# Two running totals per column slice, transfers moved between two queues, and decay products in plain fp32

## What was changed

It makes three edits. The running total of a slice becomes two totals, one for even and one for odd row tiles, so that an add waits for the add before the last instead of the last; the two totals are kept for two slices in turn, and TensorE adds them up in its products with ones. ScalarE's queue starts with two early blocks instead of four, SyncE's sends the others, and SyncE's small row transfers stand after block 3 instead of block 5. The decay products use `ab_raw` and `X_T` in plain fp32 (one product per row tile instead of three), so the split of `ab_raw` goes away, and the wait for the low operands stands before piece 24.

```diff
-EARLY_ACT = 4
+EARLY_ACT = 2
...
-        acc = at("acc", [2, D], 141)
+        acc = at("acc", [2, 2, 2 * HC], 141)
...
-        ab_hi = at("ab_hi", [KT, 16], 195, F32R)
-        ab_lo = at("ab_lo", [KT, 16], 196, F32R)
...
             for n in range(EARLY_ACT, 32):
                 load_early(n)
-                if n == 5:
+                if n == 3:
                     for r in range(1, len(ROW_TILES)):
                         load_rows(r, rows_landed)
...
                 for x in range(2):
                     for j in range(PK):
-                        mm = mul(flat(n)[:, PK * x + j:PK * x + j + 1], acc[:, x, (PK * s + j) * P:(PK * s + j + 1) * P],
-                                 ones[:, 0:1])
+                        for y in range(2):
+                            c0 = HC * x + P * j
+                            mm = nc.tensor.matmul(flat(n)[:, PK * x + j:PK * x + j + 1], acc[:, s % 2, y, c0:c0 + P],
+                                                  ones[:, 0:1], start=y == 0, stop=y == 1)
...
-                pe.wait_ge(gd["ab_hi"], 1)
-                pe.wait_ge(gd["ab_lo"], 1)
-                pe.wait_ge(op_lo, 4)
+                pe.wait_ge(rest_landed, 64)
+                pe.wait_ge(h32_ready, SLICES)
                 n = TILE[("gs", 0, "ab")]
                 tile_free(n)
                 for kt in range(KT):
                     o = flat(n)[0:16, 0:SEQ]
-                    nc.tensor.matmul(o, ab_hi[:, kt], op_a[0][:, kt], start=kt == 0, stop=False)
-                    nc.tensor.matmul(o, ab_hi[:, kt], op_a[1][:, kt], start=False, stop=False)
-                    mm = nc.tensor.matmul(o, ab_lo[:, kt], op_a[0][:, kt], start=False, stop=kt == KT - 1)
+                    mm = nc.tensor.matmul(o, ab_raw[:, kt], X_T[:, kt], start=kt == 0, stop=kt == KT - 1)
...
                     c, k = n // KP, n % KP
+                    if n == EARLY_STEPS:
+                        pe.wait_ge(op_lo, 4)
...
-            act.wait_ge(rest_landed, 64)
-            f(ab_hi[:], ab_raw[:], ACT.Copy, gd["ab_hi"])
             round_early(3)
...
                 for k in range(4):
                     kt = 4 * (n % 4) + k
-                    if kt:
-                        dve.wait_ge(ada_used, 4 * n + k)
-                    add_ada(c_act[:, kt:kt + 1], early_at(n)[:, k], acc[:, :, HC * s:HC * (s + 1)], kt == 0)
+                    if kt >= 2:
+                        dve.wait_ge(ada_used, 4 * n + k - 1)
+                    add_ada(c_act[:, kt:kt + 1], early_at(n)[:, k].rearrange("p x n -> p (x n)"), acc[:, s % 2, kt % 2], kt < 2)
...
-            dve.wait_ge(gd["ab_hi"], 1)
-            tt(ab_lo[:], ab_raw[:], ab_hi[:].bitcast(F32), ALU.subtract, gd["ab_lo"])
             early_low(2)
             early_low(3)
```

## The computation

```python
def first_block(x, c, w_ada, b_ada, pre_mix_norm, ..., w_in, ...):
    ...
    c_act = jax.nn.silu(c)
    for l in range(DEPTH):
        mod = c_act @ w_ada[l] + b_ada[l]              # 2048 x 12288
        sh_m, sc_m, gt_m, sh_f, sc_f, gt_f = jnp.split(mod[:, None, :], N_MOD, axis=-1)
        h = rmsnorm(x, pre_mix_norm[l]) * (1.0 + sc_m) + sh_m
        proj = h @ w_in[l]                             # its last 16 columns: decay and beta of the heads
        o_hg = hgrn2_group(proj[..., :HG_COLS], lb_all[l], hg_norm[l])
        o_gdn = gdn_group(proj[..., HG_COLS:], gdn_conv_w[l], gdn_a_log[l], gdn_dt_bias[l], gdn_norm[l])
        ...
```

## Baseline

| | |
|---|---|
| median of three runs | 2764.79 us (2762.07 to 2766.53) |
| profiled execution: its time / its span | 2772.02 us / 2768.9 us |
| TensorE (PE) busy | 2684.0 us, 97% |
| VectorE (DVE) busy | 1900.8 us, 69% |
| ScalarE (ACT) busy | 1282.7 us, 46% |
| DMA traffic | 578.35 MB, mean 209 GB/s |
| granted TensorE clock, mean | 0.987 of full |
| PE busy / clock, 30 to 60 us | 23.73 of 30 us / 1.00 |
| PE busy / clock, 90 to 120 us | 26.21 of 30 us / 0.89 |
| PE busy / clock, 120 to 150 us | 22.32 of 30 us / 0.83 |
| PE busy / clock, 180 to 220 us | 39.84 of 40 us / 1.00 |

### Its profile

How to read it: one execution, slowest core, us unless ns; L and a number is a source line. 1 busy time by engine, 2 the same in 40 slices (tenths; PEclk the granted TensorE clock), 3 DMA queues, 4 the chain that set the end, 5 groups by cost and what they waited for, 6 DMA issues and landing times.

```text
span 2768.9 us, 37458 instructions
## 1 busy us (share of the span) xinstructions
PE 2684.0 (97%) x13838; PEld 2200.6 (79%) x13838; DVE 1900.8 (69%) x2172; ACT 1282.7 (46%) x1529; POOL 27.4 (1%) x17
## 2 busy tenths in 40 slices
PE   4899999998999999999989999999999999999998
PEld 2368888876888888888868888888888888888887
DVE  5888787988666666666676556555557666666667
ACT  2054453665544444444454544444554444444444
POOL 0000000000000000000000000000000000000000
PEclk9899999999999999999999999999999999999999
DMA  9988778876666676766645456665556666666664
GB/s 347 346 251 248 225 249 249 200 244 228 223 223 213 213 220 205 220 205 221 207 132 175 145 164 194 197 198 191 188 182 188 188 188 189 188 186 188 189 189 160
DMA packets 299097, 578.35 MB, mean 209 GB/s; under 512 B 20187, under 2 KB 53749, under 8 KB 298101
## 3 DMA queue, kind: packets, MB, share of 16 engines
q1 hardware_dynamic: 287972, 558.10, 65.1%
q10 hardware_dynamic: 11024, 18.88, 2.0%
HBM read 574.81 MB, written 2.10 MB: 208 GB/s over the span
## 4 chain that ended last, share of the span: by engine, by line
PE 89%; DVE 5%; DMA 2%; ACT 1%; issue 1%; ACTq 0%; SPq 0%; DVEq 0%
PE bank L488 23%; PE bank L489 23%; PE bank L493 23%; PE bank L503 9%; PE bank L508 4%; PE bank L781 4%; PE bank L778 2%; DVE acc L2028 2%; DMA early<-in_w_ada 2%; PE bank L518 1%; DMA raw<-in_w_in 1%; DVE hg_t L1991 1%; DVE w_lo L478 1%; PE bank L1192 1%; ACT w_hi L473 0%
## 5 line engine op out<-in xcount | busy, mean ns | idle before, releaser
L478 DVE TENSOR_TENSOR w_lo<-raw,w_hi 128x1024 fp32r<-128x1024 f32 x856 | 1043.5, 1226 | 623.6 <-ACT w_hi L473 621.2
L473 ACT ACTIVATE w_hi<-raw 128x1024 fp32r<-128x1024 f32 x856 | 904.9, 1059 | 1167.8 <-PE bank L493 823.6
L488 PE MATMUL bank<-w_hi,op_a 128*128 128x512 f32 x1664 | 665.0, 400 | 1.3 <-issue 1.3
L489 PE MATMUL bank<-w_hi,op_a 128*128 128x512 f32 x1664 | 651.6, 392 | 0.0
L493 PE MATMUL bank<-w_lo,op_a 128*128 128x512 f32 x1664 | 446.8, 390 | 0.0
L488 PEld LDWEIGHTS bank<-w_hi,op_a 128*128 128x128 f32 x1664 | 314.4, 189 | 69.8 <-issue 5.3
L493 PEld LDWEIGHTS bank<-w_lo,op_a 128*128 128x128 f32 x1664 | 313.6, 188 | 66.2
L489 PEld LDWEIGHTS bank<-w_hi,op_a 128*128 128x128 f32 x1664 | 314.6, 189 | 62.8 <-issue 1.0
L488 PE MATMUL bank<-w_hi,hid_hi 128*128 128x512 f32 x832 | 325.2, 391 | 0.0
L489 PE MATMUL bank<-w_hi,hid_lo 128*128 128x512 f32 x832 | 324.0, 389 | 0.0
L503 PE MATMUL bank<-op_a,w_hi 128*128 128x512 f32 x1024 | 258.0, 394 | 1.5 <-DVE op_a L1991 1.5
(11 more groups left out here) (268 smaller groups left out, 2239.9 us busy)
## 6 DMA issues: line engine op xcount, KB each, us to landing
raw<-in_w_ff SPq DMA_DIRECT2D x256, 512.0 KB, 3.8
raw<-in_w_in SPq DMA_DIRECT2D x240, 512.0 KB, 4.7
raw<-in_ffn_w_up SPq DMA_DIRECT2D x176, 512.0 KB, 4.3
ada_raw<-in_w_ada SPq DMA_DIRECT2D x96, 512.0 KB, 6.0
raw<-in_ffn_w_down SPq DMA_DIRECT2D x88, 512.0 KB, 4.7
early<-in_w_ada SPq DMA_DIRECT2D x56, 512.0 KB, 10.7
raw<-in_w_out SPq DMA_DIRECT2D x32, 512.0 KB, 5.3
ada_raw_f<-in_w_ada SPq DMA_DIRECT2D x32, 512.0 KB, 4.8
```

The costliest lines, as they stand in the source:

```text
L473: nc.scalar.activation(w_hi[:, gj % RAW], raw[:, j % RAW], ACT.Copy).then_inc(hi_ready, 1)
L478: nc.vector.tensor_tensor(w_lo[:, gj % RAW], raw[:, j % RAW], w_hi[:, gj % RAW].bitcast(F32), ALU.subtract).then_inc(lo_ready, 1)
L488: nc.tensor.matmul(where[:, t], hi(kt + k, tok), w_hi[:, s, k], start=first and k == 0, stop=False)
L489: nc.tensor.matmul(where[:, t], lo(kt + k, tok), w_hi[:, s, k], start=False, stop=False)
```

## Forecast, written ahead of the run

The first 164 us were taken as bound by transfers, each microsecond there reaching the end. Terms -2.7 + 1 + 2 + 1.4 = +1.7 us, less about 2 us for ScalarE, gave no change that counts: 2764.0 us, range 2756 to 2771.

## Timing with the edit

New time over old: 1.0027, so close to no change.

The changed kernel took 2771.79 us (median of 7, 2769.49 to 2774.86) against 2764.53 us for the kernel before in the same comparison: a ratio of 1.0027, with a 95% interval of 1.0015 to 1.0038, or 7 us slower. A second comparison, further down, gave 1.0017 (1.0006 to 1.0028).

What follows compares the result with a forecast made beforehand.

Steps and rivals of the forecast that it cites:

- decay products: On TensorE between two pieces: plain fp32 was to take 6.9 us where 5.46 us was taken, 1.4 more.
- doubled sums: Each slice's totals need twice the matmuls; on TensorE's path this was charged as twice about 1 us.
- a new hole in the transfers: Near 19 us, SyncE's blocks five and six behind the small row transfers may open a hole; charged 1 us.
- an old hole closed: Transfers at 85 to 93 us: VectorE frees the six block buffers earlier, so the hole should close, 2.1 us gained.
- the last adds: On VectorE, the last block's four adds were to end 0.6 us earlier.
- an earlier start of ScalarE: ScalarE, held 10 us by its last four early transfers, starts earlier once freed of them; say 2 us given back.
- the forecast's own sum: For the first 164 us: -2.7 + 1 + 2 + 1.4 = +1.7 us, before the early ScalarE start.
- the lower clock: Faster rival: earlier starts add up, last totals come 8 us sooner, TensorE loses less clock; about 2758 us, chance 0.24.

Runs made afterwards that it cites:

- A second comparison: The changed kernel timed again with no edit, against the kernel before on the same chip: 2772.19 against 2768.59 us, ratio 1.0017.
- all eleven traces of this study: Before (two), queue edit, decay edit, totals, totals and queues, changed (four), changed with TensorE kept at work; last early block landed at 138.1 to 140.7 us.

## Afterwards

### Why the prediction was wrong

A change within 0.2% was forecast, 2764.0 us; it took 2771.79, beside 2764.53 for the kernel before. The forecast set charges of 4.4 us (decay products 1.4, doubled sums 2, a new hole in the transfers 1) against gains of 4.7 us (an old hole closed 2.1, the last adds 0.6, an earlier start of ScalarE 2). That sum is -0.3 us; the forecast stood 0.8 us below the 2764.79 known then, and the other half microsecond has no step. The charge for the decay products came about as forecast, and most of the gains did not come.

- **Main cause: TensorE's own work behind the last totals, 2.5 us more of it, with next to no gain ahead of it.** This work stands in a row that nothing overlaps: last sums, pieces 20 to 22, decay products, piece 23, and from there TensorE hardly idles to the end. The row took 20.3 and 20.4 us in two traces of the kernel before and 22.9 us in three of four traces of the changed one (24.7 in the other). Put into the kernel before alone, the decay edit made the row 22.1 us: 7.01 instead of 5.46 us for the products in plain fp32, and 0.2 us in the piece behind. The doubled sums add 0.8 us (1.84 instead of 1.05), which makes the 22.9. And the row began no earlier: at 143.0 us in the mean of the four traces, against 142.7 in the two of before. Timed alone, the decay edit made the kernel slower by a ratio of 1.0013 (1.0005 to 1.0022), the two totals by 1.0010 (1.0001 to 1.0019), and the two moves between the queues not at all (1.0001, 0.9990 to 1.0012).
- **The step that failed first: that faster adds close the hole in the transfers and give 2.1 us.** The hole at 85 to 93 us was taken for buffers that VectorE freed too late. The packets say something else. The DMA view of 84 to 93 us (busy tenths of the engines and GB/s, each in 40 slices; packets), first of the kernel before, then of the changed one:

```profile
DMA  9999999999979889998969899989979989999999
GB/s 347 350 355 300 302 241 217 176 165 140 137 117 154 220 294 374 382 389 247 174 147 193 220 193 162 233 255 241 241 205 305 355 328 337 346 364 369 378 378 369
DMA packets 4157, 2.41 MB, mean 268 GB/s; under 512 B 2560, under 2 KB 3547, under 8 KB 4157
```

```profile
DMA packets 4227, 2.69 MB, mean 298 GB/s; under 512 B 2510, under 2 KB 3462, under 8 KB 4227
```

  Some 2,500 packets under 512 bytes pass there in both kernels. They belong to the small transfers that SyncE sends just before, above all the 16 decay columns of `w_in` (128 KB in runs of 64 bytes), issued at 80.9 us before and 83.6 us after. In the kernel before the engines stayed as busy from 85 to 87 us as in the 2 us ahead (1.14 against 1.09 of full, packet times added up) while the rate fell from 354 to 179 GB/s. The Trainium skill, page "DMA: Bandwidth & Descriptors", section Specifications, asks for 512 bytes or more for the full rate of a transfer; the trace agrees. From 87 to 91 us the engines' share was 0.92 to 0.94, so a smaller part of the hole, about 0.6 us by these shares (an estimate), may have another cause, late buffers among them. The hole moved by some 3 us and shrank a little: against 357 GB/s the two slices of 4.25 us lost 0.77 MB before and 0.52 MB after, so 0.7 us came back instead of the 2.1 forecast. No kernel that moves those transfers was run, so that they make most of the hole is read from the traces and not shown by a change.
- **The second: that ScalarE's earlier start gives back 2 us.** With two early blocks on ScalarE's queue instead of four, and nothing else but the moved row transfers, TensorE's first sums came about 3 us earlier, and the last early block of `w_ada` landed at 139.3 us, against 138.4 and 139.0 in two traces of before. In all eleven traces of this study it landed between 138.1 and 140.7 us, whatever was faster ahead of it: the slices around 110 us carry some 360 GB/s in both kernels. The Trainium skill, page "DMA: Bandwidth & Descriptors", section Specifications, gives about 358 GB/s as the share of one core; these rows agree, though the slice from 13 to 17 us carries more, 400 and 403 GB/s.
- **The last adds** were to end 0.6 us earlier. Four adds went from 3.11 to 2.74 us, so 0.37. In two traces of the changed kernel the last sums started at 142.1 and 141.8 us, against 143.2 and 142.3, so 0.2 to 1.4 us were gained there; in the two others they started at 143.0 and 145.2.
- **The charges** held for the decay products, 1.4 us (1.55, and 0.2 behind them), and were too high elsewhere: 2 us for two sums on TensorE's path (0.8; that of the slice before is hidden by transfers), 1 us for a new hole near 19 us (the slices from 17 to 25 us carried 307 and 324 GB/s instead of 348 and 328, 0.5 us). In the first two traces of the changed kernel piece 23 ends at 164.8 us in the mean and in those of before at 163.0: +1.8 us, where the forecast's own sum without the 2 us for ScalarE was +1.7. That these agree is luck: the charges on TensorE's path were 2.5 us, not 4.4, and the gains 0.8 us, not 2.7.
- **The step that was missing: TensorE's clock in the last slices.** The forecast named the lower clock only as something that a faster kernel would lose less to. In two further traces of the changed kernel piece 23 ended at 167.7 and 168.1 us. In one the last three pieces took 12.11 instead of 10.41 us, with 0.87 of the clock granted; in the other the sums and pieces before them took 17.0 us, and the last sums waited for that, not for the totals. In the first two traces, too, the last sums started 0.9 us after the last add had ended (141.2 and 142.1 us in the first): the pieces before them ran partly at the lower level and took 13.01 and 13.35 instead of 10.55 us. With the two totals alone, the last three pieces took 13.39 us at 0.74. In the kernel before, the lower level came at 125 to 135 us in both traces, while transfers were waited for, and cost nothing that can be seen: TensorE was back just when the last totals were done. So the mean end of piece 23 is 166.4 us in four traces against 163.0 in two, +3.3 us, 2.5 us of it added work, the rest the lower level less the small gain ahead. The two timed comparisons say +4.7 (1.7 to 7.8) and +7.5 us (4.1 to 10.5). What these leave over, 1.4 and 4.2 us, could not be assigned; the few traces need not have caught the two kernels at their means.

What stays open is why the lower level falls later with two totals. After the last sums have started it was seen in four of the seven traces of kernels with two totals and in none of the four without. The two totals shift TensorE's waits (in the first traces 3.4 instead of 7.7 us ahead of slice seven's sums), and that this is the reason was only argued. The one test of it, products of no use put into the waits of the changed kernel, cut the time at the lower level up to piece 23 from 27.3 to 17.1 us and made the kernel no faster (1.0023 of before, against 1.0017 without them); in its one trace the lower level then fell into the last pieces (13.37 us). The Trainium skill, page "TensorE: Matmul & The Clock Gate", section "What's actually happening", says that the gate's steps are not tied to the kernel's start, so that one kernel shows the lower level at different places from run to run; the four traces of the changed kernel agree, as after 122 us it began at 127.4 us in two of them and at 124.3 and 145.8 us in the others.

### What to carry to other kernels

Where a stretch is bound by transfers, a faster engine inside it only waits longer; price a change there by what it does behind the last landing, where every product added to the engine that goes on is paid in full. Before a dip in a rate is put down to a late buffer, count the packets in it by size. And where the effect sought is about a thousandth, take more than one trace of each kernel before spans are compared: here two executions of one kernel differed by more than the change.

### What the runs showed of the hardware

Letting an add wait for the add before the last, instead of the last, saved 0.09 us of 0.78 (four adds: 3.11 to 2.74 us). One add took 0.75 us in both kernels; what changed is that the next now starts 0.66 us after it and not 0.79, so before it has ended. The Trainium skill, page "VectorE: DVE Perf Modes", section "The DRAIN you can't avoid", has the same time for eight copies with and without a semaphore between them, and yet says of an instruction that nothing holds back that it starts earlier; the measurement here goes with the second.

Executions of the kernel before on one chip ranged from 2762.61 to 2774.82 us. Two traces of that kernel, of spans 2768.9 and 2763.6 us, differ by 4.4 us behind piece 23, and 4.0 of these are half the difference of their time at the lower clock level there.
